# Layer three's rotations by shuffles, sine tables finished behind the first output turn, and a shorter key selection

## The chip, the cores and the metric

One core of one Trainium2 chip runs the whole kernel in one launch. The metric is the device time of one execution in microseconds, as a median of several runs. A profile is one execution of its own.

## The reference

Three transformer layers run on 512 tokens of width 1024, in fp32. Layer one mixes with windowed attention and an RWKV scan, layer two with two softmax attentions. Layer three is the one the change is about: it projects the normed input to twenty-two tiles, rotates queries and keys by the position's angle, scores all keys with a small indexer, keeps the 128 best per query and attends to those. Each layer ends in a convolved, gated feed-forward block.

```python
def rope_tables(positions):
    inv_freq = ROPE_THETA ** (-jnp.arange(0, ROT_DIM, 2, dtype=jnp.float32) / ROT_DIM)
    ang = positions.astype(jnp.float32)[..., None] * inv_freq
    return jnp.cos(ang), jnp.sin(ang)

def apply_partial_rope(x, cos, sin):
    half = ROT_DIM // 2
    xr = x[..., :ROT_DIM].astype(jnp.float32)
    x1, x2 = xr[..., :half], xr[..., half:]
    rot = jnp.concatenate([x1 * cos - x2 * sin, x2 * cos + x1 * sin], axis=-1)
    return jnp.concatenate([rot.astype(x.dtype), x[..., ROT_DIM:]], axis=-1)

# dsa_attention, one block of 128 queries
logits = jnp.einsum('bqhd,bkd->bqhk', iqb, ik).astype(jnp.float32)
score = jnp.einsum('bqhk,bqh->bqk', jax.nn.relu(logits), iwb.astype(jnp.float32))
score = jnp.where(kpos[None, None, :] <= qpos[None, :, None], score, -jnp.inf)
_, sel = lax.top_k(score, top_k)          # top_k = 128
valid = sel <= qpos[None, :, None]
# ... softmax over the selected keys only

# odd_mixer, layer three
cq = apply_partial_rope(cq.reshape(b, s, DSA_HEADS, HEAD_DIM), cs, sn)
c_kv = rms_norm_2(ckv, kv_norm)
k_rope = apply_partial_rope(ckr, cos, sin)
iq = apply_partial_rope(ciq.reshape(b, s, IDX_HEADS, IDX_DIM), cs, sn)
ik = apply_partial_rope(cik, cos, sin)
```

## The kernel before

Activations lie transposed, 128 features on the partitions and 512 tokens along the free dimension. Every weight tile (a "slot") is 128 columns of up to 8 x 128 rows. SyncE loads it into one of two `raw` buffers, ScalarE cuts the upper half into one of four `whi` buffers (`split_hi` L309, `hi_in_loop` L898), GpSimd subtracts to get the lower half `wlo` (L313), and TensorE makes three passes for each of the 8 row blocks (L326 to L328), 24 matmuls a full slot. A load waits for the lower half two slots before it, an upper half waits for TensorE's last use four slots before it, and cuts are issued two slots ahead (`AHEAD`).

**`ffn`** (L864). The up turns make four tiles each; VectorE convolves, gates and cuts them into `ghi` and `glo`. Then come four down turns of four slots: (tile 0, first half), (tile 1, first half), (tile 0, second half), (tile 1, second half). They accumulate in banks 4 and 5, from which VectorE copies the result behind the third and the fourth slot (L1109, semaphore `taken`), and the next turn's first slots wait for that. In the first half of layer one's feed-forward (`angles=True`) the cosine and sine tables are made between the up and the down turns: `Tables.dve` is ten VectorE operations, the last of them `r` (L367); `Tables.act` two sines on ScalarE (L371, L372), which wait for `r`; `Tables.last_dve` three more on VectorE. On ScalarE's queue the sines stand ahead of the cuts of the first down turn, on VectorE's all thirteen operations stand ahead of the first copy.

**`project`** (L617). For each tile TensorE makes the three passes, ScalarE copies the bank out (L689, `free`), and GpSimd multiplies by the norm's factor `rs` (L637, `scaled`), besides its lower halves. A `side` adds work. Layer three's mixer (`odd_mixer`) has two projections. In the first, of four tiles (`iq` twice, `ik`, `ciw`), `RotateTiles` rotates three. In the second, of eighteen tiles, `Indexer` makes the key scores (`first_pe`, `first_act`), rotates five tiles (four `cq` and `kr`), finds the 128 best keys of each query and writes the mask `keep`, and norms `ckv`. The next stage starts when every engine is through.

**`Rotate`** (L551) swaps the two halves of the rotated features by a matmul with a permutation matrix `sw` into a bank (L569), and VectorE multiplies that by the sines (L576), the tile by the cosines (L577) and adds both (L580). TensorE waits for the scaled tile before the swap. **`Shuffle`** (L582) does the same without TensorE: VectorE shuffles partitions into a bank (L596), and three products and sums follow (L598, L599, L601). Layer two uses it already.

**The selection.** VectorE finds the eight greatest scores of each row (`max`, L2359) and strikes them out in `work` (`match_replace`, L2362), for three tiles of 256, 384 and 512 keys; there are sixteen rounds, the last without the strike. Eight further steps over the three tiles then build `keep` from the last threshold (L2377 to L2385) with a running count that breaks ties. The rotations are put in between the rounds.

Of the kernel before, what the change touches and what calls it, by code (L numbers as in the profile page):

```python
# [7 lines left out]
ALU = mybir.AluOpType  # L8
ACT = mybir.ActivationFunctionType
AX = mybir.AxisListType  # L10
# [3 lines left out]
P = 128  # L14
D = 1024
KD = D // P
S = 512
NT = S // P
# [6 lines left out]
TOPK = 128  # L25
# [104 lines left out]
def _program(nc, a, out, whole):  # L130
# [417 lines left out]
        def dve_after(self, dve, chain, m):  # L548
            pass

    class Rotate:  # L551


        def __init__(self, ctx, cosT, sinT):
            self.sw, self.t = sb(ctx, "sw", [P, P]), sb(ctx, "rotated", [P, 2, S])
            self.cosT, self.sinT, self.n, self.m = cosT, sinT, 0, 0
            self.got, self.swapped, self.used, self.turned = sig("got"), sig("swapped"), sig("used"), sig("turned")

        def sp(self, sp):
            cst_dma(sp, self.sw[:, :], "swap", self.got)  # L560

        def pe(self, pe, x):

            n, self.n = self.n, self.n + 1
            if n == 0:
                pe.wait_ge(self.got.h, 16)
            if n >= 3:
                pe.wait_ge(self.used.h, n - 2)
            pe.matmul(bank[4 + n % 3][:, :], self.sw[:, :], x, start=True, stop=True).then_inc(self.swapped.h, 1)  # L569

        def dve(self, dve, x):
            n, self.m = self.m, self.m + 1
            dve.wait_ge(self.swapped.h, n + 1)
            if n >= 2:
                dve.wait_ge(self.turned.h, 2 * n - 2)
            self.used.by(dve.tensor_tensor(self.t[:, n % 2, :], bank[4 + n % 3][:, :], self.sinT[:, :], ALU.mult))  # L576
            self.turned.by(dve.tensor_tensor(x, x, self.cosT[:, :], ALU.mult))  # L577
            dve.wait_ge(self.used.h, n + 1)
            dve.wait_ge(self.turned.h, 2 * n + 1)
            self.turned.by(dve.tensor_tensor(x, x, self.t[:, n % 2, :], ALU.add))  # L580

    class Shuffle:  # L582


# [279 lines left out]
    def ffn(w_up, ff, w_down, conv, first, pairs, parts, func, add, acc_to, make_lead=None, tail=None, angles=False):  # L864
# [3 lines left out]
        with ExitStack() as ctx:  # L868
# [117 lines left out]
            def _(act):  # L986
# [44 lines left out]
                def down(i, last=False):  # L1031
                    for j, (mt, k0, n) in enumerate(slots):
# [3 lines left out]
                            hi_in_loop(act, dn0 + j + AHEAD, i, height[dn0 + j + AHEAD], DN)  # L1036
                        if tail and k0 + n == pairs:
                            follow(i * mts + mt)
                if tables:
                    tables.act(act)  # L1040
                if tail:
                    act.wait_ge(products.h, 2 * ups)
                if tail:
                    for i in range(dns - 1):
                        down(i)
                else:
                    with act.Fori(0, dns - 1) as i:
                        down(i)
                w_hi.n += DN * (dns - 1)
                down(dns - 1, True)  # L1050
# [2 lines left out]
            def _(dve):  # L1053
# [38 lines left out]
                dve_chain.n = chain0  # L1092
                turn(ups - 1, (ups - 1) * per, True)
                dve_chain.n = chain0 + per * ups
                if tables:
                    chain = Chain(dve, dve_chain)
                    tables.dve(dve, chain)
                    tables.last_dve(dve, chain)
                if tail:
                    dve.memset(acc, 0.0).then_inc(summed.h, 1)  # L1100
                with dve.Fori(0, dns) as i:
                    for j, (mt, k0, n) in enumerate(slots):
                        if k0 + n == pairs:
                            dve.wait_ge(w_used.h, i * DN + (dn0 + j + 1))
                            m = i * mts + mt
                            if add:
                                dve.tensor_tensor(acc_to[:, m, :], bank[4 + mt][:, :], acc_to[:, m, :], ALU.add).then_inc(taken.h, 1)  # L1107
                            else:
                                dve.tensor_copy(acc_to[:, m, :], bank[4 + mt][:, :]).then_inc(taken.h, 1)  # L1109
                            if tail and tail[0] == "feed":  # L1110
                                dve.wait_ge(uppered.h, m + 1)
                                dve.scalar_tensor_tensor(lo[:, m, :], xT[:, m, :], pcol[:, bass.ds(m + (vec[tail[1]] + tail[2]), 1)],
                                                         hi[:, m, :].bitcast(F32), ALU.mult, ALU.subtract).then_inc(lowered.h, 1)
                            if tail:
                                dve.wait_ge(squared.h, m + 1)
                                dve.tensor_tensor(acc, acc, gate[0][:, :], ALU.add).then_inc(summed.h, 1)
            state["s"] = end

    class Unit:
# [1132 lines left out]
    class RotateTiles(Side):  # L2252


        def __init__(self, ctx, tiles_, cosT, sinT):
            self.tiles, self.rot = tiles_, Rotate(ctx, cosT, sinT)

        def sp(self, sp):
            self.rot.sp(sp)

        def pe(self, pe, free, m):
            if m in self.tiles:
                pe.wait_ge(free.h, m + 1)
                self.rot.pe(pe, self.tiles[m])

        def dve(self, dve, chain, free):
            for m in self.tiles:
                self.rot.dve(dve, self.tiles[m])

    class Indexer(Side):  # L2270
# [4 lines left out]
        def __init__(self, ctx, iq, ik, ciw, keep, masks, ukp, wuv, rotated, kr_at, ckv, ckv_at, cosT, sinT):  # L2275
            self.iq, self.ik, self.ciw, self.keep, self.masks, self.ukp, self.wuv = iq, ik, ciw, keep, masks, ukp, wuv
            self.future = masks[0][0]
            self.rotated, self.kr_at, self.ckv, self.ckv_at = rotated, kr_at, ckv, ckv_at
            self.rot = Rotate(ctx, cosT, sinT)
            self.score, self.work = (sb(ctx, n, [P, NT - 1, S]) for n in ("score", "work"))  # L2280
            self.part = sb(ctx, "part", [P, 3, S])
            self.top, self.cnt = sb(ctx, "top", [P, NT - 1, 8]), sb(ctx, "cnt", [P, NT - 1])
            self.iwt = sb(ctx, "iwt", [P, NT, 4])
            self.sq = sb(ctx, "sq", [P, S])
            (self.got, self.turned, self.logit, self.clipped, self.added, self.found, self.struck, self.squared, self.summed,
             self.meaned, self.rooted) = (sig(n) for n in ("got", "turned", "logit", "clipped", "added", "found", "struck",
                                                           "squared", "summed", "meaned", "rooted"))
            self.order = [(n, h) for n in range(1, NT) for h in range(4)]

        def sp(self, sp):  # L2290
            self.rot.sp(sp)
            for dst, name in self.masks:
                cst_dma(sp, dst, name, self.got)
            sp.dma_start(self.ukp[:, :, ROT:HD], a["od_w_uk_2"][0]).then_inc(self.got.h, 16)
# [18 lines left out]
                act.activation(self.part[:, x % 3, 0:(n + 1) * P], bank[4 + x % 3][:, 0:(n + 1) * P], ACT.Relu).then_inc(self.clipped.h, 1)  # L2313

        def pe(self, pe, free, m):
            if m == 1:
                pe.wait_ge(self.clipped.h, len(self.order))
            if m in self.rotated:
                pe.wait_ge(free.h, m + 1)
                self.rot.pe(pe, self.rotated[m])  # L2320
            if m == self.ckv_at + 2:
                pe.wait_ge(self.squared.h, 1)
                pe.matmul(bank[7][:, :], ones, self.sq[:, :], start=True, stop=True).then_inc(self.summed.h, 1)
# [9 lines left out]
        def dve(self, dve, chain, free):  # L2333
# [21 lines left out]
            for i in range(self.ROUNDS):  # L2355
                for n, w in tiles_:
                    if i:
                        dve.wait_ge(self.struck.h, 3 * (i - 1) + n)
                    dve.max(self.top[:, n - 1, :], (self.work if i else self.score)[:, n - 1, w]).then_inc(self.found.h, 1)  # L2359
                for n, w in tiles_ if i < self.ROUNDS - 1 else []:  # L2360
                    dve.wait_ge(self.found.h, 3 * i + n)
                    dve.match_replace(self.work[:, n - 1, w], self.top[:, n - 1, :], (self.work if i else self.score)[:, n - 1, w], -3e38)\  # L2362
                       .then_inc(self.struck.h, 1)
                if i in rotations:
                    self.rot.dve(dve, self.rotated[rotations[i]])
                if i == self.ROUNDS - 5:
                    dve.wait_ge(self.summed.h, 1)
                    dve.tensor_scalar(self.part[:, 0, :], bank[7][:, :], 1.0 / P, EPS, ALU.mult, ALU.add).then_inc(self.meaned.h, 1)
            dve.wait_ge(self.found.h, 3 * self.ROUNDS)

            def each(op):
                for n, w in tiles_:
                    ins = op(self.score[:, n - 1, w], self.work[:, n - 1, w], self.keep[:, n - 1, w], self.top[:, n - 1, 7:8],
                             self.cnt[:, n - 1:n])
                chain(ins)
# [12 lines left out]
            chain(dve.scalar_tensor_tensor(self.ckv, self.ckv, col("kv_norm"), self.part[:, 1, :], ALU.mult, ALU.mult))  # L2388
# [184 lines left out]
```

## Time and profile before

| | |
|---|---|
| median of 3 runs | 2236.3 us (2231.35 to 2239.7) |
| profiled execution, its own time | 2234.74 us |
| its span | 2232.9 us |
| TensorE (PE) busy | 2117.2 us, 95% |
| VectorE (DVE) busy | 1209.0 us, 54% |
| GpSimd (POOL) busy | 983.5 us, 44% |
| ScalarE (ACT) busy | 860.9 us, 39% |
| mean granted TensorE clock | 0.978 of full speed |

In the rows PE is TensorE's matmul, PEld its weight load, DVE VectorE, ACT ScalarE, POOL GpSimd and SPq SyncE's DMA issues. Times are microseconds from the span's start unless marked ns. The granted clock is 1.00 at 2.4 GHz and 0.50 at 1.2 GHz. Matmuls are pipelined, so a row's duration is longer than its distance from the next.

### The profile page before, as it was taken

Reading aid. Unit: us, or ns where it says so; the run is one execution under the profiler, and the core shown is the slowest. Engines: PE = TensorE matmul, PEld = TensorE weight load, DVE = VectorE, ACT = ScalarE, POOL = GpSimd, SP = SyncE. Lnnn points to the kernel's source line nnn. Section 1 sums busy time; section 2 is a strip of 40 time slices with the busy share of each in tenths; the row PEclk is TensorE's granted clock in tenths of the full one; section 3 lists DMA queues with packets and bytes.
Section 4 is the critical chain, followed back from the end, with each engine's and each line's share of the span. In section 5 each row is a group of like instructions: output and inputs, shape, how many; then the busy total and the mean of one; then the engine's idle time right before and its main releaser. Section 6 shows DMA issues by size and latency. Waiting matters only on the chain. (4 is left out here: it accounts for less than half of the span.)

```text
span 2232.9 us, 34252 instructions
## 1 busy us (share of the span) xinstructions
PE 2117.2 (95%) x12698; PEld 1708.6 (77%) x12698; DVE 1209.0 (54%) x1936; ACT 860.9 (39%) x1349; POOL 983.5 (44%) x522
## 2 busy tenths in 40 slices
PE   7998888999999999899889999999999889999998
PEld 5767766788788888788668888888676668888887
DVE  5466345677217771461654777711696654777501
ACT  5454234333223332432664333332324744333332
POOL 5232013444444444376643444444466633444442
PEclk9999998999999999999999999999999989999999
DMA  5210012233332333243003333333332013333332
GB/s 157 58 53 22 14 40 81 83 97 102 95 94 76 97 99 101 74 133 95 20 20 95 94 94 94 90 98 103 84 91 57 1 39 95 94 94 99 93 97 88
DMA packets 347097, 179.09 MB, mean 80 GB/s; under 512 B 20843, under 2 KB 344038, under 8 KB 346862
## 3 DMA queue, kind: packets, MB, share of 16 engines
q1 hardware_dynamic: 346332, 175.40, 27.5%
q10 hardware_dynamic: 370, 2.20, 0.2%
q8 instruction: 71, 1.16, 0.2%
q14 instruction: 36, 0.29, 0.0%
q0 software_dynamic: 288, 0.03, 0.0%
HBM read 175.47 MB, written 2.13 MB: 80 GB/s over the span
## 5 line engine op out<-in xcount | busy, mean ns | idle before, releaser
L313 POOL TENSOR_TENSOR wlo<-raw,whi 128x1024 fp32r<-128x1024 f32 (+3 forms) x347 | 788.2, 2273 | 1075.0 <-ACT whi L898 612.6
L326 PE MATMUL banks<-xhi,whi 128*128 128x512 f32 x1672 | 658.9, 394 | 5.1 <-DVE cb L1072 3.9
L328 PE MATMUL banks<-xhi,wlo 128*128 128x512 f32 x1672 | 651.9, 390 | 0.0
L327 PE MATMUL banks<-xlo,whi 128*128 128x512 f32 x1672 | 651.7, 390 | 0.0
L326 PEld LDWEIGHTS banks<-xhi,whi 128*128 128x128 f32 x1672 | 314.5, 188 | 75.4 <-issue 7.2
L328 PEld LDWEIGHTS banks<-xhi,wlo 128*128 128x128 f32 x1672 | 314.4, 188 | 66.4
L327 PEld LDWEIGHTS banks<-xlo,whi 128*128 128x128 f32 x1672 | 314.5, 188 | 66.2 <-issue 2.2
L997 ACT ACTIVATE cb<-banks,conv 128x512 f32<-128x512 f32 x152 | 118.0, 779 | 442.8 <-DVE banks L1061 442.8
L898 ACT ACTIVATE whi<-raw 128x1024 fp32r<-128x1024 f32 (+2 forms) x208 | 204.9, 989 | 180.8 <-DMA raw<-in_ffn_w_out_dram 68.3
L326 PE MATMUL banks<-ghi,whi 128*128 128x512 f32 x608 | 237.7, 391 | 5.5 <-POOL wlo L313 5.5
L327 PE MATMUL banks<-glo,whi 128*128 128x512 f32 x608 | 237.3, 390 | 0.0
L328 PE MATMUL banks<-ghi,wlo 128*128 128x512 f32 x608 | 237.2, 390 | 0.0
L1061 DVE TENSOR_TENSOR banks<-banks,rs 128x512 f32<-128x512 f32 x152 | 106.0, 699 | 172.8 <-PE banks L328 155.4
L1080 DVE CAST ghi<-gv 128x512 f32 (+1 forms) x76 | 166.4, 2189 | 9.0
L309 ACT ACTIVATE whi<-raw 128x1024 fp32r<-128x1024 f32 (+3 forms) x139 | 134.7, 971 | 68.4 <-DMA raw<-in_ffn_w_out_dram 22.5
L326 PEld LDWEIGHTS banks<-ghi,whi 128*128 128x128 f32 x608 | 114.6, 189 | 29.7 <-POOL wlo L313 5.9
L327 PEld LDWEIGHTS banks<-glo,whi 128*128 128x128 f32 x608 | 114.7, 189 | 23.9
L328 PEld LDWEIGHTS banks<-ghi,wlo 128*128 128x128 f32 x608 | 114.6, 188 | 23.9
L1072 DVE SCALAR_TENSOR_TENSOR cb<-banks,conv,cb 128x510 f32<-128x510 f32 x152 | 113.8, 749 | 18.3 <-DVE cb L1070 0.3
L1070 DVE SCALAR_TENSOR_TENSOR cb<-banks,conv,cb 128x511 f32<-128x511 f32 x152 | 112.6, 741 | 6.0 <-ACT cb L997 6.0
L1107 DVE TENSOR_TENSOR xT<-banks,xT 128x512 f32 x16 | 11.1, 692 | 191.5 <-PE banks L328 191.5
L1186 POOL TENSOR_SCALAR ex<-ex,mx 128x128 f32<-128x128 f32 (+3 forms) x64 | 70.9, 1124 | 31.3 <-DVE mx L1264 31.3
(479 smaller groups left out, 2532.1 us busy)
## 6 DMA issues: line engine op xcount, KB each, us to landing
raw<-in_ffn_w_in_dram SPq DMA_DIRECT2D x88, 512.0 KB, 3.9
raw<-in_w_ffn_up_dram SPq DMA_DIRECT2D x64, 512.0 KB, 4.1
raw<-in_w_ffn_down_dram SPq DMA_DIRECT2D x32, 512.0 KB, 3.8
raw<-in_ev_w_in_dram SPq DMA_DIRECT2D x25, 512.0 KB, 4.0
raw<-in_ffn_w_out_dram SPq DMA_DIRECT2D x32, 384.0 KB, 3.5
raw<-in_ffn_w_out_dram SPq DMA_DIRECT2D x32, 320.0 KB, 3.2
raw<-in_od_w_in_dram SPq DMA_DIRECT2D x20, 512.0 KB, 3.8
raw<-in_w_in_dram SPq DMA_DIRECT2D x16, 512.0 KB, 3.9
```

What stands on the lines that cost most here:

```text
L309: w_hi.by(act.activation(whi[s % CUT][:, 0:n, :], raw[s % RAW][:, 0:n, :], ACT.Copy))
L313: return pool.tensor_tensor(wlo[c][:, 0:n, :], raw[b][:, 0:n, :], whi[c][:, 0:n, :].bitcast(F32), ALU.subtract)
L326: pe.matmul(acc, whi[b][:, k, :], hi(k), start=first and k == 0, stop=False)
L327: pe.matmul(acc, whi[b][:, k, :], lo(k), start=False, stop=False)
L328: mm = pe.matmul(acc, wlo[b][:, k, :], hi(k), start=False, stop=last and k == n - 1)
L898: act.activation(whi[s % CUT][:, 0:n, :], raw[s % RAW][:, 0:n, :], ACT.Copy).then_inc(w_hi.h, 1)
L997: act.activation(cb[j][:, :], bank[j][:, :], ACT.Identity, scale=conv[:, 2, bass.ds(c, 1)], bias=conv[:, 3, bass.ds(c, 1)])\
L1061: dve.tensor_tensor(bank[j % 4][:, :], bank[j % 4][:, :], rs, ALU.mult).then_inc(scaled.h, 1)
L1070: chain(dve.scalar_tensor_tensor(cb[j][:, 1:S], bank[j][:, 0:S - 1], conv[:, 1, bass.ds(c, 1)], cb[j][:, 1:S], ALU.mult, ALU.add))
L1072: dve.scalar_tensor_tensor(cb[j][:, 2:S], bank[j][:, 0:S - 2], conv[:, 0, bass.ds(c, 1)], cb[j][:, 2:S], ALU.mult, ALU.add).then_inc(conve ...
L1080: dve.tensor_copy(ghi[:, i * 2 + q, :], gv[q][:, :]).then_inc(upper.h, 1)
L1186: ins = pool.tensor_scalar(e[:, g, 0:w], e[:, g, 0:w], mx[u % 4][:, 2, g:g + 1], None, ALU.mult)
```

## The change

Three edits. `Rotate` goes and layer three uses `Shuffle` instead, in both projections; TensorE has no part in rotations any more, the `swap` constant isn't loaded, and VectorE waits for the scaled tile itself. In `ffn` with tables ScalarE issues the first down turn's four cuts ahead of the two sines, and VectorE copies the first down turn's two tiles out between the ten operations and the last three. In the selection the sixteenth round strikes too, and `keep` is made in one operation a tile: a key is kept where `work` was struck.

```diff
-    class Rotate:
-        def pe(self, pe, x):
-            pe.matmul(bank[4 + n % 3][:, :], self.sw[:, :], x, start=True, stop=True).then_inc(self.swapped.h, 1)
...
@@ ffn, scalar
-                if tables:
-                    tables.act(act)
                 if tail:
                     act.wait_ge(products.h, 2 * ups)
                 if tail:
                     for i in range(dns - 1):
                         down(i)
                 else:
-                    with act.Fori(0, dns - 1) as i:
+                    down(0)
+                    if tables:
+                        tables.act(act)
+                    with act.Fori(1, dns - 1) as i:
                         down(i)
@@ ffn, vector
-                if tables:
-                    chain = Chain(dve, dve_chain)
-                    tables.dve(dve, chain)
-                    tables.last_dve(dve, chain)
                 if tail:
                     dve.memset(acc, 0.0).then_inc(summed.h, 1)
-                with dve.Fori(0, dns) as i:
+
+                def leave(i):
                     for j, (mt, k0, n) in enumerate(slots):
...
+                if tables:
+                    chain = Chain(dve, dve_chain)
+                    tables.dve(dve, chain)
+                    leave(0)
+                    tables.last_dve(dve, chain)
+                with dve.Fori(1 if tables else 0, dns) as i:
+                    leave(i)
@@ RotateTiles
-            self.tiles, self.rot = tiles_, Rotate(ctx, cosT, sinT)
-        def sp(self, sp):
-            self.rot.sp(sp)
-        def pe(self, pe, free, m):
-            if m in self.tiles:
-                pe.wait_ge(free.h, m + 1)
-                self.rot.pe(pe, self.tiles[m])
+            self.tiles, self.rot = tiles_, Shuffle(cosT, sinT)
         def dve(self, dve, chain, free):
             for m in self.tiles:
+                dve.wait_ge(free.h, m + 1)
                 self.rot.dve(dve, self.tiles[m])
@@ Indexer
-            self.rot = Rotate(ctx, cosT, sinT)
+            self.rot = Shuffle(cosT, sinT)
...
         def pe(self, pe, free, m):
-            if m == 1:
-                pe.wait_ge(self.clipped.h, len(self.order))
-            if m in self.rotated:
-                pe.wait_ge(free.h, m + 1)
-                self.rot.pe(pe, self.rotated[m])
...
-                for n, w in tiles_ if i < self.ROUNDS - 1 else []:
+                for n, w in tiles_:
                     dve.wait_ge(self.found.h, 3 * i + n)
                     dve.match_replace(...)
                 if i in rotations:
+                    dve.wait_ge(free.h, rotations[i] + 1)
                     self.rot.dve(dve, self.rotated[rotations[i]])
...
-            each(lambda sc, wk, kp, thr, cnt: dve.tensor_scalar(kp, sc, thr, None, ALU.is_gt))
-            each(lambda sc, wk, kp, thr, cnt: dve.tensor_reduce(cnt, kp, AX.X, ALU.add))
-            each(lambda sc, wk, kp, thr, cnt: dve.tensor_scalar(cnt, cnt, -1.0, float(TOPK), ALU.mult, ALU.add))
-            each(lambda sc, wk, kp, thr, cnt: dve.tensor_scalar(sc, sc, thr, None, ALU.is_equal))
-
-            each(lambda sc, wk, kp, thr, cnt: dve.tensor_tensor_scan(wk, sc, sc, 0.0, ALU.add, ALU.max))
-            each(lambda sc, wk, kp, thr, cnt: dve.scalar_tensor_tensor(wk, wk, cnt, sc, ALU.is_le, ALU.mult))
-            each(lambda sc, wk, kp, thr, cnt: dve.tensor_tensor(kp, kp, wk, ALU.add))
-            each(lambda sc, wk, kp, thr, cnt: dve.tensor_scalar(kp, kp, -1.0, 1e30, ALU.add, ALU.mult))
+            for n, w in tiles_:
+                dve.wait_ge(self.struck.h, 3 * (self.ROUNDS - 1) + n)
+                dve.tensor_scalar(self.keep[:, n - 1, w], self.work[:, n - 1, w], -1e38, NEG, ALU.is_gt, ALU.mult)
```

## Rows read from the trace of the kernel before

**Rows 1.** Waits, 550 to 590: who waited for whom, total, times, longest.

```profile
ACT sinT L371 <- DVE r L367: 6.9, 1, 6.9
PE banks L326 <- POOL wlo L313: 5.5, 1, 5.5
```

**Rows 2.** Timeline of PE, layer one's down turns: start, length, work [idle before].

```profile
555.28 0.39 PE L326 MATMUL banks<-ghi,whi 128*128 128x512 f32 x1
...
571.78 0.80 PE L326 MATMUL banks<-ghi,whi 128*128 128x512 f32 x1 [5.45 <-POOL wlo L313]
...
579.24 0.39 PE L328 MATMUL banks<-ghi,wlo 128*128 128x512 f32 x1
```

**Rows 3.** Windows: length, five engines' busy time, clock, DMA share, GB/s.

```profile
571.78:576.20 4.42, 4.42 (x10) 3.48 (x11) 0.23 (x1) 0.50 (x1) 2.46 (x1) 0.50 0.54 151
```

**Rows 4.** Timeline of ACT at the same place.

```profile
559.01 1.28 ACT L371 ACT_TABLE_LOAD   x1
...
568.25 1.99 ACT L898 ACTIVATE whi<-raw 128x1024 fp32r<-128x1024 f32 x2
```

**Rows 5.** Timelines of SP's queue and POOL; page part 6, issue to landing.

```profile
552.05 3.50 SPq L293 DMA_DIRECT2D raw<-in_w_ffn_down_dram  x2
...
552.58 2.57 POOL L313 TENSOR_TENSOR wlo<-raw,whi 128x1024 fp32r<-128x1024 f32 x1 [0.56 <-ACT whi L309]
569.36 4.87 POOL L313 TENSOR_TENSOR wlo<-raw,whi 128x1024 fp32r<-128x1024 f32 x2 [14.21 <-ACT whi L898]
...
raw<-in_w_ffn_down_dram SPq DMA_DIRECT2D x32, 512.0 KB, 3.8
```

**Rows 6.** Timeline of DVE at the same place.

```profile
552.94 2.50 DVE L1080 CAST ghi<-gv 128x512 fp32r<-128x512 f32 x1
...
560.53 0.43 DVE L1080 CAST ghi<-gv 128x512 fp32r<-128x512 f32 x1
560.99 0.69 DVE L1082 TENSOR_TENSOR glo<-gv,ghi 128x512 fp32r<-128x512 f32 x1
...
566.73 0.43 DVE L367 TENSOR_SCALAR r<-ang 128x512 f32<-128x512 f32 x1
```

**Rows 7.** Timeline of PE, layer three's first projection and the next stage's start.

```profile
1576.60 1.12 PE L569 MATMUL banks<-iq,sw 128*128 128x512 f32 x2 [2.13 <-POOL iq L637]
...
1589.37 1.02 PE L569 MATMUL banks<-ik,sw 128*128 128x512 f32 x2
1593.17 0.83 PE L2299 MATMUL banks<-cst,ciw 128*128 128x128 f32 x4 [2.78 <-PEq L150]
```

**Rows 8.** Timeline of ACT, copies of three consecutive tiles, second projection.

```profile
1637.70 0.60 ACT L689 ACTIVATE ckv<-banks 128x512 f32<-128x512 f32 x1 [4.80 <-PE banks L328]
...
1644.04 0.60 ACT L689 ACTIVATE sq<-banks 128x512 f32<-128x512 f32 x1 [4.79 <-PE banks L328]
...
1649.48 0.60 ACT L689 ACTIVATE sq<-banks 128x512 f32<-128x512 f32 x1 [3.89 <-PE banks L328]
```

**Rows 9.** Timelines of POOL and DVE, first projection.

```profile
1577.73 2.39 POOL L313 TENSOR_TENSOR wlo<-raw,whi 128x1024 fp32r<-128x1024 f32 x1
...
1590.24 1.26 POOL L637 TENSOR_TENSOR ciw<-ciw,rs 128x512 f32<-128x512 f32 x1 [2.23 <-ACT ciw L689]
...
1578.37 2.29 DVE L577 TENSOR_TENSOR iq<-iq,cosT 128x512 f32<-128x512 f32 x1
...
1592.16 0.69 DVE L580 TENSOR_TENSOR ik<-ik,rotated 128x512 f32<-128x512 f32 x1
```

**Rows 10.** Timeline of DVE in layer two, the shuffle of one of eight rotations.

```profile
993.26 0.69 DVE L596 STREAM_SHUFFLE banks<-bk 128x512 f32<-128x512 f32 x1
```

**Rows 11.** Windows, the start of the second projection.

```profile
1593.17:1596.50 3.33, 3.33 (x13) 2.40 (x15) 1.05 (x4) 1.04 (x3) 0.00 (x0) 0.54 0.46 100
```

**Rows 12.** Timelines of DVE and POOL, the last operation of each in the second projection.

```profile
1696.84 1.97 DVE L2388 SCALAR_TENSOR_TENSOR ckv<-ckv,pcol,part 128x512 f32<-128x512 f32 x1
...
1705.48 1.26 POOL L637 TENSOR_TENSOR sv<-sv,rs 128x512 f32<-128x512 f32 x1 [1.79 <-ACT sv L689]
```

More of the change, by code:

```diff
@@ L549, in dve_after @@
             pass
-    class Rotate:
[L554 to L557, printed above, removed]
-        def sp(self, sp):
-            cst_dma(sp, self.sw[:, :], "swap", self.got)
-        def pe(self, pe, x):
[L564 to L568, printed above, removed]
-            pe.matmul(bank[4 + n % 3][:, :], self.sw[:, :], x, start=True, stop=True).then_inc(self.swapped.h, 1)
[L571 to L580, printed above, removed]
     class Shuffle:
@@ L2255, in __init__ @@
         def __init__(self, ctx, tiles_, cosT, sinT):
-            self.tiles, self.rot = tiles_, Rotate(ctx, cosT, sinT)
-        def sp(self, sp):
-            self.rot.sp(sp)
-        def pe(self, pe, free, m):
-            if m in self.tiles:
-                pe.wait_ge(free.h, m + 1)
-                self.rot.pe(pe, self.tiles[m])
+            self.tiles, self.rot = tiles_, Shuffle(cosT, sinT)
         def dve(self, dve, chain, free):
             for m in self.tiles:
+                dve.wait_ge(free.h, m + 1)
                 self.rot.dve(dve, self.tiles[m])
@@ L2278, in __init__ @@
             self.rotated, self.kr_at, self.ckv, self.ckv_at = rotated, kr_at, ckv, ckv_at
-            self.rot = Rotate(ctx, cosT, sinT)
+            self.rot = Shuffle(cosT, sinT)
             self.score, self.work = (sb(ctx, n, [P, NT - 1, S]) for n in ("score", "work"))
             self.part = sb(ctx, "part", [P, 3, S])
-            self.top, self.cnt = sb(ctx, "top", [P, NT - 1, 8]), sb(ctx, "cnt", [P, NT - 1])
+            self.top = sb(ctx, "top", [P, NT - 1, 8])
             self.iwt = sb(ctx, "iwt", [P, NT, 4])
@@ L2290, in sp @@
         def sp(self, sp):
-            self.rot.sp(sp)
             for dst, name in self.masks:
@@ L2368, in dve @@
                     dve.tensor_scalar(self.part[:, 0, :], bank[7][:, :], 1.0 / P, EPS, ALU.mult, ALU.add).then_inc(self.meaned.h, 1)
[L2369 to L2375, printed above, removed]
-            each(lambda sc, wk, kp, thr, cnt: dve.tensor_scalar(kp, sc, thr, None, ALU.is_gt))
-            each(lambda sc, wk, kp, thr, cnt: dve.tensor_reduce(cnt, kp, AX.X, ALU.add))
-            each(lambda sc, wk, kp, thr, cnt: dve.tensor_scalar(cnt, cnt, -1.0, float(TOPK), ALU.mult, ALU.add))
-            each(lambda sc, wk, kp, thr, cnt: dve.tensor_scalar(sc, sc, thr, None, ALU.is_equal))
-            each(lambda sc, wk, kp, thr, cnt: dve.tensor_tensor_scan(wk, sc, sc, 0.0, ALU.add, ALU.max))
-            each(lambda sc, wk, kp, thr, cnt: dve.scalar_tensor_tensor(wk, wk, cnt, sc, ALU.is_le, ALU.mult))
-            each(lambda sc, wk, kp, thr, cnt: dve.tensor_tensor(kp, kp, wk, ALU.add))
-            each(lambda sc, wk, kp, thr, cnt: dve.tensor_scalar(kp, kp, -1.0, 1e30, ALU.add, ALU.mult))
+            for n, w in tiles_:
+                dve.wait_ge(self.struck.h, 3 * (self.ROUNDS - 1) + n)
+                dve.tensor_scalar(self.keep[:, n - 1, w], self.work[:, n - 1, w], -1e38, NEG, ALU.is_gt, ALU.mult)
             dve.wait_ge(self.rooted.h, 1)
```

## The prediction

> **What bounds the kernel now.** The engine table says that TensorE is busy almost all the time, so a change is worth what it takes out of TensorE's own queue. I read the waits of the stretches that the diff touches, then TensorE's timeline there, then the engine that released it. Three places lose TensorE time.
>
> First, the feed-forward block with the tables. In the waits [rows 1] TensorE waits 5.5 us for `wlo` while ScalarE waits 6.9 us for the tables' `r`. In the timeline [rows 2] the down product begins at 555.28, its third slot only at 571.78, and that slot's last pass starts at 579.24. Granted clock is 0.50, the 1.2 GHz level, until 576.20 [rows 3].
>
> Second, layer three's first projection: TensorE stands 2.13 us before the first swap, and 2.78 us at the stage's end [rows 7]. Third, its second projection: ScalarE takes a tile every 5.44 us without a swap and every 6.34 us with one [rows 8], so a swap costs TensorE 0.90 us there, in both stages.
>
> **Part 1, the tables.** The chain of the stall: ScalarE sits in the tables' wait, and the third slot's cut starts only at 568.25 [rows 4]; GpSimd's lower half at 569.36 [rows 5]; TensorE at 571.78. Without the stall the slot's last pass would start three slots after 555.28 less one pass: 555.28 + 3 x 5.44 - 0.23 = 571.37. It started at 579.24, so 7.87 us were lost (5.45 of idle [rows 2], the rest slow clock and restart).
>
> The edit lets ScalarE run the first turn's four cuts ahead of the sines. ScalarE is free at 559.01 [rows 4]. The third slot's load was issued at 552.05 and the fourth's some 3.5 us later [rows 5]; at 3.8 us each to land [rows 5] both are there by about 559.4. Cuts at 559.0 and 560.1; GpSimd (2.4 us each) is done by about 562.6 and 565.4. TensorE wants them at 566.2 and 571.6. The next two loads follow GpSimd: cuts near 567 and 569.5, done near 571 and 574, wanted at 577.1 and 582.5. Then table load and sines, hidden: the cut behind them is wanted only at 588.
>
> What is late next is VectorE. A cast that took 0.43 us at 560.53 took 2.50 us at 552.94, while GpSimd worked from 552.58 to 555.15, and an iq product took 2.29 behind GpSimd's work from 1577.73 [rows 6, 9]. In the kernel before, GpSimd was idle during the tables; now four lower halves run beside the last `ghi`, `glo` and the ten table operations. Working through it: `glo`, which ended at 561.7 [rows 6], ends about 566.1 (the third slot needs it at 566.2); `r`, which ended at 567.16 [rows 6], can be later by at most the four lower halves, 4 x 2.4, so about 576.2 to 576.8. The first output turn's copy of bank 4 comes behind it on VectorE's queue, 0.7 us more, and TensorE waits for that copy (`taken`) at 577.1. So 0 to 0.8 us of new wait; I take 0.2. The tables' last three operations come behind the second copy and are used hundreds of microseconds later. Part 1: 7.7 us (6.9 to 7.9).
>
> The lock behind this is the Trainium skill's, "SBUF — State Buffer", section "SBUF: two separate sides": a VectorE operation in a two-port mode or with two SBUF inputs and a GpSimd operation exclude each other for a whole instruction. The trace agrees (2.50 us against 0.43). Were the operations free of each other, part 1 would be the full 7.87; by the rule as stated it is the value I take.
>
> **Part 2, first projection of layer three.** Gone from TensorE are three swaps and the wait before the first. What was 2.13 + 2 x 0.90 = 3.9 us ahead of the last tile's end (1589.37 [rows 7]) goes, and TensorE ends near 1585.4. The stage does not end there. GpSimd's scaling of `ciw` ends 2.13 us behind TensorE (1591.50 [rows 9]), now 1587.6: 5.2 us before the old end, VectorE's at 1592.85 [rows 9]. But VectorE has longer chains: a shuffle of 0.69 us [rows 10] joins each rotation, and the cosine product waits out GpSimd as before. Tile by tile: tile 0 from 1576.6; its product stands behind GpSimd until 1580.1 and the add ends 1581.4; tile 1's product stands behind the next lower half (which moves up with TensorE, to about 1582.2 to 1584.6) and ends with its add at 1585.8; tile 2 shuffles, meets `ciw`'s scaling, ends 1588.9. The shuffle writes PSUM, and the add reads it there, so I count neither as blocked. So the stage ends 3.9 us earlier; 5.2 if VectorE beats this, 1.5 if one more operation waits out a lower half. SyncE's queue loses one small load, the `swap` constant, ahead of the weight loads; only the swaps waited for it.
>
> TensorE then stands idle from 1585.4 to 1589.2, 3.8 us against 2.78. After the shorter idle it ran at the 1.2 GHz level for most of the next 3.33 us (0.54 [rows 11]); after the 5.45 us idle, 4.42 us at 0.50 [rows 3]. The logits there are paced by ScalarE and VectorE as well, so I take 0.2 us lost, at worst half of a further 3.3 us.
>
> **Part 3, second projection.** Five swaps leave TensorE's queue: 5 x 0.90 = 4.5 us. The stage ends with GpSimd's last scaling at 1706.74, behind TensorE; VectorE ended at 1698.81, 7.9 us earlier [rows 12]. VectorE gains five shuffles, 5 x 0.69 = 3.5, three strikes and three one-pass `keep` operations, and loses eight steps over three tiles, 24 operations of mostly the same widths. It ends earlier relative to TensorE even if that saved nothing but what the strikes cost, so its shuffles stay covered. Its new waits are for tiles scaled long before, and `rooted` still comes from tile 14. The selection is thus worth nothing by itself; it is the cover for the shuffles. Part 3: 4.5 us, the same at both ends of the range, since TensorE is the engine that is full there and a swap's cost is read directly.
>
> **Sum.** 7.7 + 3.9 - 0.2 + 4.5 = 15.9 us. The profiled execution took 2234.7 us (span 2232.9), so 2218.8 by its own time; it lies 1.6 us under the median of 2236.3, and on that footing the forecast is 2220.4, say 2220.
>
> **Rivals.**
> A, the forecast: gains of 14 to 18 us, 2218 to 2222. Chance 0.66.
> B, layer three gives part back: VectorE ends the first projection 2.4 us later than I have it, because one more product waits out GpSimd, and TensorE restarts at 1.2 GHz for longer (1.7). 15.9 - 4.1 = 11.8, so 2224.5. For it speaks the product stretched to 2.29 us [rows 9]; against it that the add now reads PSUM. 0.16.
> C, the stall moves to `taken`: if `glo`, the cast and the table steps wait out each GpSimd operation twice over, `r` comes 4.8 us later than 576.8, the copy 5.2 us later than TensorE wants it, and the clock falls again (4.42 us at half speed [rows 3], 2.2): 7.4 in place of the 0.2 taken, a gain of 8.7, 2228. Against it: only four lower halves are there to wait for, and GpSimd has to wait for its loads. 0.09.
> D, the tables' edit does nothing: ScalarE's first cuts are held by their loads or the sines keep their place, and the third slot is as late as before. 15.9 - 7.7 = 8.2, 2228. Against it: both loads have landed by 559.4, as worked out above. 0.05.
> E, slower: in the 18 tiles of the second projection VectorE's added operations, strikes and shuffles, hold GpSimd off. GpSimd has 5.44 - 1.3 - 2.4 = 1.7 us of slack a tile [rows 5, 8, 9]; past that TensorE waits for `wlo`, and at 1.5 us a tile beyond it 27 us are lost, 2247. Against it: the strikes fill most of that stage already, and its tiles still come every 5.44 us [rows 8]. 0.04.
>
> **How the numbers follow.** A change of 0.5%, 11 us, is about what a measurement of this kernel can tell from none; the runs of before span 8 us. Under 2225 lies nearly all of A, two thirds of B and a little of C: 0.78. Slower is E: 0.04. The rest, 0.18, is within 0.5%. The likeliest case alone reaches 2216 to 2225 with the runs' scatter; to leave out no more than two in ten with B and most of C, 2214 to 2229.
>
> **What would show it.** Right: no row of TensorE waiting for `wlo` L313 near 566; the third slot's last pass near 571.4; `f`'s first copy before 577.1; no `sw` rows; 5.44 us a tile throughout the second projection; VectorE's last add as the end of the first projection, and behind it about 3.8 us in which TensorE stood idle. Wrong: a wait for `taken` or `split_` of over 1 us; a clock of 0.50 for over 4 us behind the first projection; lower halves late in the second. The selection would be wrongly judged if VectorE ended the second projection after GpSimd.

## The result, and the profile after

| | before | changed |
|---|---|---|
| median of 6 runs | 2236.3 us (2231.4 to 2239.7) | 2220.1 us (2214.3 to 2224.5) |
| ratio, 95% interval | 1 | 0.9926 [0.9908, 0.9944] |
| profiled execution, its own time | 2234.7 us | 2214.3 us |
| its span | 2232.9 us | 2212.5 us |

The change takes 16.2 us off the median; 15.9 had been forecast. The two profiled executions differ by more, 20.4 us, so the first thing to do is to cut both at the same instructions. The windows below run from one landmark of TensorE or VectorE to the next: the first pass of the down turns, the copy of the fourth tile of `f`, the start of layer three's first projection, the start of its second, its first pass, its end; the last window is layer three's attention. Columns: the stretch, its length, busy time (and instructions) of TensorE, its weight loads, VectorE, ScalarE and GpSimd, then granted clock, DMA share, GB/s. Before:

```profile
555.28:606.98 51.70, 46.25 (x195) 37.76 (x194) 16.94 (x26) 13.28 (x15) 21.64 (x9) 0.93 0.33 95
606.98:1566.99 960.01, 935.25 (x4385) 764.45 (x4383) 474.14 (x750) 358.02 (x549) 459.51 (x237) 0.99 0.30 87
1566.99:1593.17 26.18, 21.27 (x95) 16.43 (x95) 11.31 (x12) 7.78 (x10) 14.96 (x8) 1.00 0.32 84
1593.17:1601.09 7.92, 7.92 (x28) 4.61 (x29) 4.99 (x12) 4.98 (x11) 0.00 (x0) 0.78 0.34 84
1601.09:1707.09 106.00, 103.68 (x445) 83.29 (x445) 96.50 (x186) 29.52 (x40) 69.06 (x36) 1.00 0.34 90
1717.08:1812.08 95.00, 77.23 (x672) 54.96 (x673) 63.00 (x162) 62.59 (x133) 56.32 (x48) 0.89 0.01 1
```

After:

```profile
553.55:597.41 43.86, 43.86 (x195) 36.33 (x194) 27.23 (x26) 13.07 (x15) 23.09 (x9) 1.00 0.40 112
597.41:1558.29 960.88, 936.95 (x4384) 766.09 (x4383) 475.41 (x750) 358.32 (x549) 460.00 (x237) 0.99 0.30 87
1558.29:1580.26 21.97, 18.41 (x89) 15.23 (x89) 12.84 (x18) 7.79 (x10) 14.58 (x8) 1.00 0.35 97
1580.26:1587.97 7.71, 7.71 (x28) 4.54 (x29) 5.07 (x12) 4.71 (x11) 0.00 (x0) 0.78 0.30 78
1587.97:1689.42 101.45, 99.13 (x435) 81.42 (x435) 75.03 (x181) 29.62 (x40) 66.99 (x36) 1.00 0.34 94
1699.41:1792.64 93.23, 73.91 (x672) 52.76 (x673) 62.97 (x162) 62.73 (x133) 56.39 (x48) 0.95 0.00 1
```

The down turns lose 7.84 us and TensorE is busy for all of them (43.86 of 43.86, clock 1.00 in place of 0.93). The first projection loses 4.21, the logits 0.21, the second projection 4.55. The long stretch between, layer two and its surroundings, gains 0.87. Together that is 15.9 us. The other 4.5 us of the difference between the profiles lie where nothing was edited: 1.73 ahead of the down turns, 1.77 in layer three's attention, 1.0 at the very end. They vary from profile to profile of one kernel as well (the changed kernel's second profile, `after_again`, reaches its down turns 3.3 us later than its first and takes 1.05 us longer behind the attention), so they are no part of the change.

**The down turns.** Waits of the stretch from 550 to 590 after (who waited for whom, total, times, longest):

```profile
ACT whi L867 <- DMA raw<-in_w_ffn_down_dram: 12.8, 3, 5.8
ACT sinT L371 <- DVE r L367: 3.9, 1, 3.9
```

There is no row of TensorE any more where [rows 1] had 5.5 us, though ScalarE still waits 3.9 us for `r`. The timelines of ScalarE, GpSimd and VectorE, which answer to [rows 4 to 6]; these times lie 1.73 us ahead of those of before:

```profile
557.16 1.99 ACT L867 ACTIVATE whi<-raw 128x1024 fp32r<-128x1024 f32 x2
564.94 1.07 ACT L867 ACTIVATE whi<-raw 128x1024 fp32r<-128x1024 f32 x1 [5.78 <-DMA raw<-in_w_ffn_down_dram]
568.56 1.28 ACT L371 ACT_TABLE_LOAD   x1
...
558.29 5.26 POOL L313 TENSOR_TENSOR wlo<-raw,whi 128x1024 fp32r<-128x1024 f32 x2 [4.87 <-ACT whi L867]
566.08 5.45 POOL L313 TENSOR_TENSOR wlo<-raw,whi 128x1024 fp32r<-128x1024 f32 x2 [2.53 <-ACT whi L867]
...
558.79 2.51 DVE L1050 CAST ghi<-gv 128x512 fp32r<-128x512 f32 x1
561.34 2.77 DVE L1052 TENSOR_TENSOR glo<-gv,ghi 128x512 fp32r<-128x512 f32 x1
566.51 6.30 DVE L365 SCALAR_TENSOR_TENSOR ang<-n,ang 128x512 f32<-128x512 f32 x3
573.30 0.43 DVE L367 TENSOR_SCALAR r<-ang 128x512 f32<-128x512 f32 x1
573.64 0.68 DVE L1076 COPY f<-banks 128x512 f32<-128x512 f32 x1
```

The third slot's cut starts 9.4 us sooner in the block. The four lower halves run beside VectorE's tables, and each stretches an operation: the cast takes 2.51 us where it took 0.43, `glo` 2.77 for 0.69, the three steps of L365 6.30 for 2.14. The first copy of `f` ends at 574.32; the second down turn's first pass came, undelayed, four slots of 5.44 behind 553.55, at 575.3.

**The first projection.** VectorE's last rotation, GpSimd's scaling of `ciw` and TensorE's start of the next stage, which answer to [rows 7 and 9]:

```profile
1576.82 0.69 DVE L565 STREAM_SHUFFLE banks<-ik 128x512 f32<-128x512 f32 x1
1578.15 1.06 DVE L568 TENSOR_TENSOR ik<-ik,cosT 128x512 f32<-128x512 f32 x1
1579.25 0.69 DVE L570 TENSOR_TENSOR ik<-ik,banks 128x512 f32<-128x512 f32 x1
...
1577.41 1.26 POOL L606 TENSOR_TENSOR ciw<-ciw,rs 128x512 f32<-128x512 f32 x1 [1.78 <-ACT ciw L658]
...
1580.26 0.63 PE L2265 MATMUL banks<-cst,ciw 128*128 128x128 f32 x4 [3.56 <-PEq L150]
```

VectorE still ends the stage, 1.3 us behind GpSimd, and TensorE stands 3.56 us. In the second projection ScalarE takes every tile 5.44 us behind the last where it took 6.34 with a swap [rows 8], as these two of the rotated tiles show:

```profile
1604.63 0.60 ACT L658 ACTIVATE cq<-banks 128x512 f32<-128x512 f32 x1 [3.89 <-PE banks L328]
1610.07 0.60 ACT L658 ACTIVATE cq<-banks 128x512 f32<-128x512 f32 x1 [3.89 <-PE banks L328]
```

### The profile page after: what moved, and what is told of

The parts are those of the page before. It is cut to its first block and busy times, and to the rows that moved or that the text cites. A ratio compares the mean times of both kernels' runs of the same rounds, so it can differ in the third digit from the quotient of the medians.

```text
span 2212.5 us, 34187 instructions
## 1 busy us (share of the span) xinstructions
PE 2104.8 (95%) x12682; PEld 1703.2 (77%) x12682; DVE 1201.2 (54%) x1937; ACT 860.9 (39%) x1349; POOL 983.6 (44%) x522
## 3 DMA queue, kind: packets, MB, share of 16 engines
HBM read 175.34 MB, written 2.13 MB: 80 GB/s over the span
```

## The experiments

The theory is the forecast's: each part is worth what leaves TensorE's queue, and the parts add up. The rivals are that the parts lean on each other, that VectorE's shorter work is what pays, and that only ScalarE's order matters in the tables. Stage lengths are read between the landmarks above, since a whole run scatters by several microseconds and an untouched stage repeats within 0.1 us where the clock is the same.

**The tables alone.** `e1_tables_only` is the kernel before with the edit of `ffn` alone.

```diff
+                    down(0)
+                    if tables:
+                        tables.act(act)
+                    with act.Fori(1, dns - 1) as i:
...
+                    leave(0)
+                    tables.last_dve(dve, chain)
```

> The kernel before with the edit of the tables alone: ScalarE's four cuts ahead of the sines and VectorE's first two copies ahead of the tables' last three operations; layer three as before. Theory (the parts add up, each by what leaves TensorE's queue): the down turns' block gives back 7.8 us as in the changed kernel, layer three nothing, so 0.9965 of before, 2228.5 us. Rival (the block's gain was a matter of the clock in one execution): under 5 us in the block.

Ratio 0.9967 [0.9947, 0.9987], 2229.3 us. The block took 43.84 us, so the whole gain is there without layer three's edits. Layer three's first projection, with code as before, took 27.82 us in place of 26.18; that is taken up below.

**The shuffles alone, and the selection alone.** `e5_shuffles_only` has the tables and the selection of before. `e3_selection_only` has the tables and the swaps of before.

```diff
-            self.tiles, self.rot = tiles_, Rotate(ctx, cosT, sinT)
+            self.tiles, self.rot = tiles_, Shuffle(cosT, sinT)
```

> The kernel before with the shuffles alone, in both projections of layer three; tables and selection as before. Theory (the parts add up): the down turns' block stays at 51.7 us, the first projection takes 22.0, the second 101.5, so 8.7 to 10 us less than before (the first projection of before took 26.2 us in one profile and 27.8 in two others, by the granted clock): 0.9955 to 0.996. Rival (the parts lean on each other, the shuffles paying only with the short selection or the earlier tables): the two projections together keep less than 6 us of it.

```diff
-                for n, w in tiles_ if i < self.ROUNDS - 1 else []:
+                for n, w in tiles_:
...
+                dve.tensor_scalar(self.keep[:, n - 1, w], self.work[:, n - 1, w], -1e38, NEG, ALU.is_gt, ALU.mult)
```

> The kernel before with the short selection alone. Theory (VectorE is not the bound of the second projection): VectorE ends that stage over 20 us earlier, the stage still takes 106.0 us, and the time is that of before, 0.998 to 1.002. Rival (VectorE's work holds GpSimd or TensorE up there): the stage is 2 us or more shorter.

The shuffles: 0.9958 [0.9943, 0.9972], 2228.8 us; down turns 51.71 us, first projection 21.97, logits 7.71, second projection 101.47, as in the changed kernel. The selection: 1.0001 [0.9990, 1.0011]; its second projection took 106.04 us. The last operations of VectorE there:

```profile
1676.58 1.11 DVE L2371 TENSOR_SCALAR keep<-work 128x256 f32<-128x256 f32 x3
1695.51 3.35 DVE L2373 RECIPROCAL part<-sq 128x512 f32<-128x512 f32 x1 [17.82 <-ACT sq L2331]
```

VectorE has `keep` ready 17.8 us before it can go on, and nobody is earlier for it. The expectation that it would end the stage over 20 us earlier was wrong: the norm of `ckv` waits for ScalarE's root, so VectorE ends 13.3 us ahead of the stage's end where it ended 8.3 us ahead. That the parts add up is shown by the stages: 7.86 us in the block with the tables alone, 4.21 and 4.53 in the two projections with the shuffles alone, nothing with the selection alone, against 7.84, 4.21 and 4.55 together. Beside this the clock shifts stages that an edit does not touch, as the last section shows. The ratios agree with it (0.9967 x 0.9958 x 1.0001 = 0.9926), though each is known to 0.001 to 0.002 only, so that the fourth digit is chance.

**The changed kernel with the long selection.** `e2_long_selection` asks whether the short selection is needed as cover for the shuffles.

```diff
-                for n, w in tiles_:
+                for n, w in tiles_ if i < self.ROUNDS - 1 else []:
...
+            each(lambda sc, wk, kp, thr, cnt: dve.tensor_scalar(kp, kp, -1.0, 1e30, ALU.add, ALU.mult))
```

> The changed kernel with the selection of before (fifteen strikes and the eight further steps). Theory (the selection is only cover for the shuffles): VectorE ends the second projection at about the time of GpSimd's last scaling, since 7.9 us of slack lose 5 x 0.65 for shuffles and 4.5 that TensorE is earlier, which leaves 0.2 us; so the stage keeps its gain of 4.5 us within 1 us and the kernel is as fast as the changed one, 0.9925 to 0.993 of before. Rival (VectorE is the bound of that stage and the shorter selection is what pays): the stage is 4 us or more longer than in the changed kernel, 0.9945 or above.

0.9914 [0.9896, 0.9931], 2219.3 us, no slower than the changed kernel; second projection 101.50 us. The last operation of VectorE and of GpSimd in that stage:

```profile
1691.97 1.97 DVE L2350 SCALAR_TENSOR_TENSOR ckv<-ckv,pcol,part 128x512 f32<-128x512 f32 x1
...
1695.17 1.26 POOL L606 TENSOR_TENSOR sv<-sv,rs 128x512 f32<-128x512 f32 x1 [1.78 <-ACT sv L658]
```

VectorE ends at 1693.94, still 2.5 us ahead of GpSimd's 1696.43. The expectation had 0.2 left, because it counted the five shuffles in full, 3.25 us; VectorE ended 98.66 us into the stage where it had ended 97.72 us into it before, 0.9 us later. So the selection pays nothing, not even as cover; it only widens the margin.

**ScalarE's order alone.** `e4_scalar_order_only` has ScalarE's cuts ahead of the sines, but VectorE's thirteen table operations in one piece ahead of the first copy.

```diff
+                    down(0)
+                    if tables:
+                        tables.act(act)
...
                     tables.dve(dve, chain)
                     tables.last_dve(dve, chain)
```

> The kernel before with ScalarE's order alone: its four cuts ahead of the sines, VectorE still does all thirteen table operations ahead of the first copy. Theory (VectorE's queue is what is late next): the first copy waits for the sines and the last three operations, which wait out GpSimd, and comes 4 to 7 us after TensorE wants its bank; TensorE stands that long at the second down turn and restarts at the lower clock (1 to 2.2 us), so of 7.8 us only 0 to 3 remain. Rival (only ScalarE's order matters): all 7.8 us remain, no wait of TensorE near 575.

One run, 2239.8 us, which by itself says little; the block took 50.88 us, so 0.8 of the 7.8 us are left. Timelines of VectorE, of TensorE at its second down turn, and of GpSimd:

```profile
576.50 0.43 DVE L367 TENSOR_SCALAR r<-ang 128x512 f32<-128x512 f32 x1
578.14 0.69 DVE L377 TENSOR_TENSOR r<-r 128x512 f32<-128x512 f32 x1 [1.22 <-ACT r L372]
578.87 0.43 DVE L378 TENSOR_SCALAR cosT<-r 128x512 f32<-128x512 f32 x1
579.33 2.45 DVE L379 TENSOR_SCALAR sinT<-sinT,fr 128x512 f32<-128x512 f32 x1
582.12 1.29 DVE L1110 COPY f<-banks 128x512 f32 x2 [0.34 <-DVE sinT L379]
...
582.87 0.80 PE L326 MATMUL banks<-ghi,whi 128*128 128x512 f32 x1 [4.18 <-DVE f L1110]
...
579.14 4.86 POOL L313 TENSOR_TENSOR wlo<-raw,whi 128x1024 fp32r<-128x1024 f32 x2 [4.41 <-ACT whi L898]
```

The stall moves from `wlo` to `taken`: TensorE stands 4.18 us, and the block is 7.0 us longer than with both orders; the 2.8 us between are the restart and passes at the lower clock (0.50 over the 4.1 us behind the wait). This half of the tables' edit is worth next to nothing without the other. The other half alone was not run.

**How near `taken` is.** `e6_four_more` puts four more operations on VectorE ahead of the first copy of the changed kernel.

```diff
                     tables.dve(dve, chain)
+                    for _ in range(4):
+                        chain(dve.tensor_scalar(tables.n, tables.n, 1.0, None, ALU.mult))
                     leave(0)
```

> The changed kernel with four more table operations of 0.46 us (n = 1.0 x n) on VectorE ahead of the first copy, 1.85 us in all. Theory (the copy has a margin of 1.0 us: it ended at 574.3, and TensorE's second down turn took the bank at 575.35): TensorE stands 0.8 us there, or 3 if one of the four also waits out a lower half. Rival (the margin is larger, TensorE runs on behind the copy): no new wait.

One run, 2220.9 us. Timelines of VectorE and TensorE:

```profile
575.26 1.81 DVE L1088 TENSOR_SCALAR n<-n 128x512 f32<-128x512 f32 x4
577.10 1.29 DVE L1076 COPY f<-banks 128x512 f32<-128x512 f32 x2
...
577.85 0.50 PE L326 MATMUL banks<-ghi,whi 128*128 128x512 f32 x1 [0.72 <-DVE f L1076]
```

A wait of 0.72 us is there. The second down turn starts 22.70 us behind the first, where it started 21.78 us behind it in the changed kernel, 0.9 us later; so of the 1.86 us by which the copy came later, 0.9 to 1.0 were free, as expected (1.0). That is the whole margin. The block took 44.92 us, 1.06 more; the last 0.14 are lost behind the wait.

**What stretches VectorE.** `e8_n_bank` keeps the tables' `n` in a bank of PSUM; `e7_cos_bank` copies the cosine table into a bank ahead of the first projection's rotations.

```diff
-            self.ang, self.n, self.r = (sb(ctx, x, [P, S])[:, :] for x in ("ang", "n", "r"))
+            self.ang, self.r = (sb(ctx, x, [P, S])[:, :] for x in ("ang", "r"))
+            self.n = bank[6]
```

> The changed kernel with the tables' n in a bank of PSUM. Theory (the three scalar_tensor_tensor steps took 6.30 us in place of 2.14 because both inputs lie in SBUF and they wait out two lower halves of GpSimd): they take 2.2 us, r comes 4 us earlier, the first copy still comes behind it with 5 us of margin, and the time is the same within 0.5 us, since TensorE had no wait there. Rival: they stay at 4 us or more.

One run, 2219.9 us; the block took 43.88 us, as in the changed kernel. Timelines of VectorE and GpSimd:

```profile
570.32 0.70 DVE L363 TENSOR_SCALAR banks<-banks 128x512 f32<-128x512 f32 x1
571.78 2.14 DVE L366 SCALAR_TENSOR_TENSOR ang<-banks,ang 128x512 f32<-128x512 f32 x3
573.96 1.87 DVE L367 TENSOR_SCALAR ang<-ang 128x512 f32<-128x512 f32 x1
...
570.71 4.84 POOL L313 TENSOR_TENSOR wlo<-raw,whi 128x1024 fp32r<-128x1024 f32 x2 [2.68 <-ACT whi L868]
```

With one operand in PSUM the three steps take 2.14 us in the middle of GpSimd's two lower halves (570.71 to 575.55), against 6.30. So these steps wait when both inputs lie in SBUF, and not when one lies in PSUM. But `r` came only 1.9 us sooner behind `glo`, not 4: the next operation, SBUF to SBUF, waits in their place (1.87 for 0.43), and the steps that now go through PSUM take 0.70 in place of 0.43. The first copy then had 2.9 us of margin, not 5.

```diff
         def dve(self, dve, chain, free):
+            chain(dve.tensor_copy(bank[6][:, :], self.rot.cosT[:, :]))
+            self.rot.cosT = bank[6]
             for m in self.tiles:
```

> The changed kernel, with the cosine table copied into a free bank of PSUM ahead of the three rotations of layer three's first projection, so that the cosine product reads one operand there. Theory (those products wait out GpSimd because both operands lie in SBUF, and VectorE sets the stage's end): the three products take 0.7 us each in place of 2.79, 2.16 and 1.06, VectorE ends ahead of GpSimd's scaling of ciw, the stage ends 1.3 us earlier; 1.3 us less in all. Rival (the products are slow by what they wait for, not by the operand's place): unchanged, 0 us.

> The changed kernel once more, beside the two below and for the scatter of stages that no edit touches. Theory: 0.9925 of before, the four stretches (down turns, first and second projection, rest) as in its first profile within 0.3 us but for the stages with many small matmuls, which differ with the granted clock by 1 to 3 us.

The changed kernel, once more beside it: 0.9907 [0.9891, 0.9924], 2219.7 us. With the cosine bank: 0.9902 [0.9886, 0.9919], 2218.4 us. The two can't be told apart by their times, but by their stages: the first projection took 20.76 us in place of 22.00. VectorE's second tile, and TensorE at the stage's end:

```profile
1572.79 0.70 DVE L567 TENSOR_TENSOR banks<-banks,sinT 128x512 f32<-128x512 f32 x1
1573.40 0.68 DVE L568 TENSOR_TENSOR iq<-iq,banks 128x512 f32<-128x512 f32 x1
...
1580.42 0.63 PE L2267 MATMUL banks<-cst,ciw 128*128 128x128 f32 x4 [2.33 <-PEq L150]
```

The product takes 0.68 us where it took 2.16, GpSimd's scaling ends the stage, and TensorE stands 2.33 us. The clock then stays at 1.00 through the logits, and these take 6.83 us in place of 7.71, which had not been expected. Of the 2.1 us that the two stages give, the profile loses 1.7 again ahead of the attention, in code that no edit touches: the product of `ckv` and `ukp` took 5.37 us where it took 3.67, behind the same wait of 2.32 us.

**A faster version.** `e9_direct` is the last one with, besides, the last tile of both projections of layer three and of layer two's made by VectorE from its bank.

```diff
+                if direct:
+                    dve.wait_ge(w_used.h, s0 + n)
+                    dve.tensor_tensor(dst(n - 1), bank[(n - 1) % 4][:, :], rs, ALU.mult)
```

> e7, and in both projections of layer three and the one of layer two VectorE makes the last tile straight from its bank times rs; ScalarE's copy and GpSimd's scaling of that tile go. Theory (each of these stages ends with that tile's copy and scaling, 2.1 us behind TensorE): each ends about 1.2 us earlier, 3.6 us more than e7, 4.9 less than the changed kernel. Rival (the stage's end is set elsewhere, by the barrier or VectorE): no more than e7.

0.9878 [0.9861, 0.9894], 2212.8 us (2208.4 to 2213.7), against 2219.7 of the changed kernel beside it (2218.3 to 2220.5): 6.9 us, of which 4.9 had been expected. The first projection took 19.47 us, the second 100.23, 1.2 to 1.3 less each; layer two's stretch took 958.05 in place of 960.86. The end of the first projection, and behind `...` 8 us of layer two from the first product behind its attention (`hi`, which waits 2.06 us in both), in `e7_cos_bank` and in `e9_direct`, as windows with the columns of above:

```profile
1575.55 0.69 DVE L672 TENSOR_TENSOR ciw<-banks,rs 128x512 f32<-128x512 f32 x1 [0.68 <-PE banks L328]
...
1576.55 0.63 PE L2271 MATMUL banks<-cst,ciw 128*128 128x128 f32 x4 [1.03 <-PEq L150]
...
1138.56:1146.56 8.00, 8.00 (x24) 5.78 (x25) 4.30 (x7) 3.16 (x6) 0.00 (x0) 0.79 0.00 1
1137.54:1145.54 8.00, 8.00 (x30) 5.76 (x31) 4.57 (x8) 4.71 (x8) 1.54 (x1) 1.00 0.00 1
```

The wait at the stage's end falls from 3.56 to 1.03 us. What the edits were meant to give is there and no more: 2.5 us in the first projection, 1.2 in the second, 1.3 in layer two's, 5.0 in all for 4.9 expected. The rest is clock: 0.9 us in the logits, as in `e7_cos_bank`, and 1.6 us in layer two behind the wait for `hi`: there the clock stays at 1.00 in `e9_direct`, while it fell in the other eleven profiles (0.57 to 0.61 over the 4 us behind the wait). What keeps it up was not tried.

## Why the prediction was right, point by point

**Part 1, the tables.** Forecast 7.7, measured 7.84 (7.86 alone). The stall's loss of 7.87 was read rightly from three rows. That VectorE's queue would be late next was right too, and `e4_scalar_order_only` shows what it costs without the second half of the edit. Its lateness was worked out a little too large: `r` ended at 573.73, which is 575.5 in the times of before, against 576.2 to 576.8. Each of the four lower halves held up one operation, but for 2.08 us and not 2.4 (the cast, `glo`, and two of the three steps of L365), 8.3 us in all. So the 0.2 us of wait that I took were not there, and the margin was 0.9 to 1.0 us, by `e6_four_more`. Rival C would have needed several times that; rival D is out by `e1_tables_only`.

**Part 2, the first projection.** Forecast 3.9, measured 4.21. The walk tile by tile held: adds at 1581.4, 1585.8 and 1588.9 in the times of before, measured (8.70 us earlier) 1581.5, 1585.6 and 1588.6. The end is VectorE's and the 1.3 us behind GpSimd are those of the locked products, by `e7_cos_bank`. Of rival B the late product did not come.

**The clock behind it.** Forecast 0.2 us lost, measured 0.2 gained. The low clock took the same share of the logits (0.78 over the stretch, before and after), although TensorE had stood 3.56 us in place of 2.78. The step that a longer idle time costs more did not come true: 2.78 us of it took 0.78 (before, `e3_selection_only`, `e4_scalar_order_only`), and 3.56 us took 0.78 in all six profiles that have it. With 2.33 us and 1.03 us, in `e7_cos_bank` and `e9_direct`, the clock stayed at 1.00, but with 2.78 us it did so too in `e1_tables_only`.

**Part 3, the second projection.** Forecast 4.5, measured 4.55: 0.90 a swap. Here one step was wrong. The prediction called the selection the cover for the shuffles (and worth nothing by itself, which held). `e2_long_selection` shows that the shuffles stay covered without it, with 2.5 us left, and `e3_selection_only` that it is worth nothing by itself. Rival E is out as well: GpSimd's work in that stage is 66.99 us against 69.06, no longer than before.

**What was left out.** A loss of 0.87 us between the down turns and layer three, in layer two's projection, is in none of the terms. That stretch took 960.0 to 960.1 us in the kernels with the old tables (before, `e5_shuffles_only`, `e3_selection_only`) and 960.6 to 961.1 in those with the new order (but for `e9_direct`, which changes a tile of it, and for `e6_four_more`, whose down turns end 1.06 us later: 960.06). It is taken up in the last section. With it the terms of the sum are 7.84 + 4.21 + 0.21 + 4.55 - 0.87 = 15.9 us, where the forecast had 7.7 + 3.9 - 0.2 + 4.5 = 15.9: the total is nearer than its terms were, by luck. So is the median's 2220.1 us for the 2220 forecast, since the runs spread over 10 us.

## What to carry to other kernels

On a queue of the engine that bounds the kernel, read three rows of a stall (its start, its end, and the first pass at the old pace) and the loss with its slow clock is known to a tenth of a microsecond. When one engine is let go ahead, look at whose queue is next: here one half of the edit alone was worth 0.8 us and both 7.8, with a margin of 1.0 us. Shorter work on an engine that isn't the bound is worth nothing until something puts it at the end of a stage, and then the place of its operands counts: one operand moved to PSUM took VectorE out of GpSimd's way.

## What the runs showed of the hardware that was not expected

**The same idle time costs a clock fall in one place and not in another.** In layer three's first projection TensorE stands 2.13 us before the first swap. In the kernel before the stage then took 26.18 us at a clock of 1.00, and 26.20 with the short selection; in the two kernels with the new order of the sines and the old rotation (`e1_tables_only`, `e4_scalar_order_only`) it took 27.82 and 27.79. The windows row of `e1_tables_only` for the stage that had 1.00 before:

```profile
1559.61:1587.43 27.82, 22.92 (x95) 17.32 (x95) 10.00 (x12) 7.78 (x10) 14.93 (x8) 0.94 0.30 79
```

At the stage's end all four stand 2.78 us. There `e1_tables_only` alone has it the other way round: its logits ran at 1.00 and took 6.83 us, those of the other three at 0.78 and took 7.9. Layer two's projection shows the same in the loss of 0.87 us. Its first 10.5 us before and in the changed kernel:

```profile
915.46:926.00 10.54, 5.08 (x22) 4.22 (x23) 7.10 (x10) 5.83 (x8) 5.11 (x2) 0.60 0.44 115
```

```profile
905.87:916.40 10.53, 5.43 (x20) 4.77 (x21) 5.98 (x9) 5.59 (x8) 5.12 (x2) 0.50 0.37 89
```

The idle time ahead of its first sums is 2.55 us in both. Of the twelve profiles, those with the old tables have 0.60 or 0.61 there and those with the new order 0.50, but for `e6_four_more` again (0.60). It does not go with how much shorter the down turns are: 0.8 us less (`e4_scalar_order_only`) has 0.50, 6.8 us less (`e6_four_more`) has 0.60, and 7.8 us less has 0.50. What differs is where the stage starts, counted from the first down turn: 360.2, 360.2, 360.3 and 353.4 us behind it in the four profiles with 0.60, 359.4 and 352.3 us in the eight with 0.50. That it repeats is shown (26.2 or 27.8 us, 0.60 or 0.50, nothing between); what it is tied to was not tried. It is worth 0.9 to 1.6 us a stage here, as much as a small edit. The Trainium skill, "TensorE: Matmul & The Clock Gate", section "What's actually happening", says that the window in which the activity is watched is free-running and does not reset when a kernel starts, and that the same kernel can come out differently from run to run for it. These profiles show no such scatter at the start of layer two: the three with the old tables, whose code is the same up to it, agree (0.60, 0.60, 0.61), and so do the six with the changed kernel's code up to it (0.50).

**Stages with many small matmuls scatter from profile to profile.** Layer three's attention, the same code everywhere, took 95.0, 93.2, 91.1, 93.6, 93.6, 94.1 and 93.4 us in seven profiles (before, changed, `e1_tables_only`, `e2_long_selection`, `after_again`, `e7_cos_bank`, `e9_direct`), and 93.5 to 95.2 us in the other five. Those at a clock of 0.89 took 95.0 to 95.2 us, those at 0.93 took 93.4 to 93.6. The clock is not all of it: at 0.94 to 0.95 the changed kernel took 93.2 us and `e1_tables_only` 91.1. The spread is as wide as a term of the sum. The difference of two spans (20.4 us) would have misjudged a change of 15.9 us by a quarter; the stage lengths do not.
